# Adaptive-norm modulation in three column groups, laid beside other stages

**Profiler page.** The page is one execution under the profiler, slowest core; times in us unless marked ns, Lnnn a source line. Parts: engine busy times, 40 slices in busy tenths (PEclk is TensorE's granted clock), DMA queues, the critical chain, the costliest instruction groups (busy, mean ns, idle before and its releaser), DMA issues. The chain is left out here.

```text
span 4334.9 us, 61183 instructions
## 1 busy us (share of the span) xinstructions
PE 3734.7 (86%) x23175; PEld 3059.2 (71%) x23175; DVE 1608.8 (37%) x2578; ACT 1225.2 (28%) x2108; POOL 1127.5 (26%) x688
## 2 busy tenths in 40 slices
PE   8689999796899999976989987688599449999996
PEld 1358888773499998976989973344355349998995
DVE  0226556435321122114014439688544451122112
ACT  1314444413222322324222220233222212322332
POOL 0010000010244554442110017233200024554552
PEclk9799999997899999997999998799699669999998
DMA  6200000126688888852212239333433438788875
GB/s 238 80 14 10 8 10 9 44 78 228 234 299 302 283 281 298 300 175 74 74 51 82 78 103 385 141 131 131 182 138 121 170 110 302 273 291 299 297 267 209
DMA packets 354968, 736.79 MB, mean 170 GB/s; under 512 B 24381, under 2 KB 82194, under 8 KB 342226
## 3 DMA queue, kind: packets, MB, share of 16 engines
q1 hardware_dynamic: 316016, 629.03, 40.3%
q0 software_dynamic: 25504, 73.15, 5.9%
q10 hardware_dynamic: 13378, 33.69, 2.0%
HBM read 636.83 MB, written 98.99 MB: 170 GB/s over the span
## 5 line engine op out<-in xcount | busy, mean ns | idle before, releaser
L1401 POOL TENSOR_TENSOR moe_wd_lo<-moe_wd,moe_wd_hi 128x2048 fp32r<-128x2048 f32 x128 | 575.1, 4526 | 13.4 <-ACT moe_wd_hi L1499 12.8
L1460 PE MATMUL banks<-moe_xT,mix_wg 128*128 128x144 f32 x4096 | 522.3, 288 | 3.3 <-ACT moe_xT L1493 3.3
L1460 PEld LDWEIGHTS banks<-moe_xT,mix_wg 128*128 128x128 f32 x4096 | 514.8, 191 | 6.8 <-issue 4.1
L1460 PE MATMUL banks<-moe_xT,mix_wu 128*128 128x144 f32 x4096 | 517.4, 286 | 0.0
L1460 PEld LDWEIGHTS banks<-moe_xT,mix_wu 128*128 128x128 f32 x4096 | 508.2, 190 | 0.0
L1559 DVE TENSOR_TENSOR moe_hid_p<-moe_sg,banks 128x96 f32<-128x96 f32 (+1 forms) x96 | 23.4, 244 | 885.5 <-ACT moe_sg L1515 885.5
L1499 ACT CAST moe_wd_hi<-moe_wd 128x2048 fp32r<-128x2048 f32 x128 | 236.5, 1896 | 35.1 <-DMA moe_wd<-in_moe_w_down 34.8
L1391 POOL DMA_INDIRECT res<-moe_sg,moe_id_s x32 | 51.8, 1619 | 710.3 <-DVE moe_sg L1577 710.3
L97 PE MATMUL banks<-moe_wd_hi,moe_hid_hi 128*128 128x512 f32 x512 | 205.7, 402 | 0.0
L97 PE MATMUL banks<-h_hi,conv_w_hi 128*128 128x384 f32 x576 | 195.5, 339 | 11.6 <-DVE conv_w_lo L1966 10.8
L98 PE MATMUL banks<-moe_wd_lo,moe_hid_hi 128*128 128x512 f32 x512 | 202.6, 396 | 0.0
(11 more groups left out here) (380 smaller groups left out, 7605.2 us busy)
## 6 DMA issues: line engine op xcount, KB each, us to landing
mix_wg<-in_moe_w_gate SPq DMA_DIRECT2D x64, 2048.0 KB, 7.9
mix_wu<-in_moe_w_up SPq DMA_DIRECT2D x64, 2048.0 KB, 12.8
moe_wd<-in_moe_w_down SPq DMA_DIRECT2D x64, 2048.0 KB, 15.2
start_m_w<-in_w_mod SPq DMA_DIRECT2D x12, 2048.0 KB, 8.8
topk_m_w<-in_w_mod SPq DMA_DIRECT2D x12, 2048.0 KB, 10.3
states_x<-d_xs SPq DMA_DIRECT2D x18, 1024.0 KB, 9.9
d_hin<-states_h ACTq DMA_DIRECT2D x18, 1024.0 KB, 8.8
ssd_hin<-d_hin SPq DMA_DIRECT2D x18, 1024.0 KB, 9.7
```

The costliest lines, as they stand in the source:

```text
L1401: pool.tensor_tensor(wd_lo[:, half, ks], wd[:, half, ks], wd_hi[:, half, ks].bitcast(F32), ALU.subtract).then_inc(dlo_ok, 1)
L1460: last = pe.matmul(PS[:, bank, CAP * (f - a):CAP * (f - a + 1)], w[:, f // 4, k, P * (f % 4):P * (f % 4) + P], xT[:, k, :], start=(k == 0) ...
```

**Timings so far.**

| | before |
|---|---|
| median of 3 runs | 4339.77 us |
| profiled execution | 4336.56 us, span 4334.9 us |
| TensorE busy | 3734.7 us (86%) |
| VectorE busy | 1608.8 us (37%) |
| ScalarE busy | 1225.2 us (28%) |
| GpSimd busy | 1127.5 us (26%) |
| mean DMA rate | 170 GB/s |

**Computes.**

```python
mods = silu(cond) @ w_mod[l] + b_mod[l]          # cond = c_ctx (context rows) or c (sample rows); w_mod[l]: 1024 x 6144, f32
sh1, sc1, g1, sh2, sc2, g2 = split(mods, 6)      # 1024 columns each; l = 0, 1
h = rms_norm(x, norm1_g[l]) * (1 + sc1) + sh1    # x: 128 context rows, 1024 sample rows, width 1024
x = x + g1 * mixer(h)                            # l = 0: latent attention; l = 1: bidirectional Mamba-2
h = rms_norm(x, norm2_g[l]) * (1 + sc2) + sh2
x = x + g2 * expert_choice_moe(h)                # 16 experts, the rows with the highest affinity
y = rms_norm(x, final_norm_g)
```

**Patch.**

`Modulation` now works on groups of 2048 columns of `w_mod` (shift 1 and scale 1; gate 1 and shift 2; scale 2 and gate 2). Each load is a slab of 128 rows by 2048 columns (1 MB) into a ring of four. Four matmuls of 512 columns, on four groups of 32 array columns, write 32 partitions each of one bank; the condition matrix is padded with zeros to 32 columns. ScalarE copies the bank out, four 128x128 transposes turn it, and one VectorE addition with the bias gives the 16 columns. In layer 0 the first two groups are computed in the first stage together with the first norm, and the third at the end of "proj". In layer 1 the first two groups stay in "topk0" and the third is in the layer's first norm. The gate rows are built at the start of each output projection, from the columns.

```diff
@@ class Modulation @@
-    CH = 6 * D // 512
-    def __init__(self, st, g, io, l):
-        self.w = st.sb("m_w", [P, 4, KD, 512])
...
+    R = 4
+    ROWS, COLS = 7, 6
+    def __init__(self, st, g, io, l, groups, ring=4):
+        self.g, self.io, self.l, self.groups, self.R = g, io, l, groups, ring
+        self.w = st.sb("m_w", [P, ring, 4, 512])
+        self.row = st.sb("m_row", [P, 512])
+        self.w_in = [st.sem(f"m_w_in{i}") for i in range(ring)]
         self.row_mm, self.row_ok = st.sem("m_row_mm"), st.sem("m_row_ok")
+        self.col_mm, self.col_ok, self.done = st.sem("m_col_mm"), st.sem("m_col_ok"), st.sem("m_done")
     def sync(self, sp):
+        for n in range(KD * len(self.groups)):
+            i, k = self.groups[n // KD], n % KD
+            if n >= self.R:
+                sp.wait_ge(self.row_mm, n - self.R + 1)
+            sp.dma_start(self.w[:, n % self.R].rearrange("p u n -> p (u n)"),
+                         self.io["w_mod"][self.l, P * k:P * k + P, 2048 * i:2048 * i + 2048]).then_inc(self.w_in[n % self.R], 16)
+    def tensor(self, pe, at, k0=0, k1=KD):
+        PS, g = self.g.PS, self.g
+        for k in range(k0, k1):
+            n = KD * at + k
+            if k == 0 and at:
+                pe.wait_ge(self.row_ok, at)
+            pe.wait_ge(self.w_in[n % self.R], 16 * (n // self.R) + 16)
             for u in range(4):
+                last = pe.matmul(PS[32 * u:32 * u + 32, self.ROWS, :], g.cond[:, k], self.w[:, n % self.R, u], start=(k == 0),
+                                 stop=(k == KD - 1))
+            last.then_inc(self.row_mm, 1)
+    def turn(self, pe, at):
         PS, g = self.g.PS, self.g
+        pe.wait_ge(self.row_ok, at + 1)
+        if at:
+            pe.wait_ge(self.col_ok, at)
+        for m in range(4):
+            last = pe.transpose(PS[:, self.COLS, P * m:P * m + P], self.row[:, P * m:P * m + P], g.ident[:])
+        last.then_inc(self.col_mm, 1)
+    def scalar(self, act, at):
+        act.wait_ge(self.row_mm, KD * at + KD)
+        if at:
+            act.wait_ge(self.col_mm, at)
+        act.copy(self.row[:], self.g.PS[:, self.ROWS, :]).then_inc(self.row_ok, 1)
+    def vector(self, dve, at):
         PS, g, l = self.g.PS, self.g, self.l
+        i = self.groups[at]
+        dve.wait_ge(self.col_mm, at + 1)
+        bias = g.bcol[:, 48 * l + 16 * i:48 * l + 16 * i + 16].rearrange("p (u m) -> p m u", u=4)
+        dve.tensor_tensor(g.modc[:, l, 16 * i:16 * i + 16, :].rearrange("p (u m) c -> p m u c", u=4),
+                          PS[:, self.COLS, :].rearrange("p (m u r) -> p m u r", u=4, r=32)[:, :, :, 0:2],
+                          bias.unsqueeze(3).to_broadcast([P, 4, 4, 2]), ALU.add).then_inc(self.col_ok, 1)
+        dve.wait_ge(self.col_ok, at + 1)
+        w, at_g = ((0, V_N1), (1, V_N2))[i > 0]
+        for b0, b1, j in ((0, 1, 0), (1, NB, 1)):
+            nb = b1 - b0
+            if i != 2:
+                m0 = (0, 24)[i]
+                dve.tensor_copy(g.shift[:, l, w, :, b0:b1],
+                                g.modc[:, l, m0:m0 + 8, j:j + 1].to_broadcast([P, KD, nb])).then_inc(self.done, 1)
+            if i != 1:
+                m0 = (8, None, 32)[i]
                 dve.scalar_tensor_tensor(
                     out=g.gain[:, l, w, :, b0:b1],
+                    in0=g.modc[:, l, m0:m0 + 8, j:j + 1].to_broadcast([P, KD, nb]), scalar=1.0,
+                    in1=g.vcol[:, at_g + 8 * l:at_g + 8 * l + 8].unsqueeze(2).to_broadcast([P, KD, nb]),
                     op0=ALU.add, op1=ALU.mult).then_inc(self.done, 1)
...
+def start(nc, g, io, hT):
     with Stage(nc, "start") as st:
         rows_a = st.sb("rows_a", [2 * 48, P])
         rows_b = st.sb("rows_b", [V_ALL, P])
         rows_c = st.sb("rows_c", [MC, 3 * P])
+        x = st.sb("x", [P, NB, D])
+        ssq = st.sb("ssq", [P, NB])
+        root = st.sb("root", [P, NB])
+        rstd = st.sb("rstd", [P, NB])
+        xn = st.sb("xn", [P, 3, D])
         small, made = st.sem("small"), st.sem("made")
-        turned, cols, cond_ok = st.sem("turned"), st.sem("cols"), st.sem("cond_ok")
-        mod = Modulation(st, g, io, 0)
+        turned_s, cols, cond_ok = st.sem("turned_s"), st.sem("cols"), st.sem("cond_ok")
+        x_in = [st.sem(f"x_in{i}") for i in range(3)]
+        sq, ms, rt, rs, xn_ok = st.sem("sq"), st.sem("ms"), st.sem("rt"), st.sem("rs"), st.sem("xn_ok")
+        turned, ev_a, ev_d = st.sem("turned"), st.sem("ev_a"), st.sem("ev_d")
+        mod = Modulation(st, g, io, 0, [0, 1])
         PS = g.PS
+        def out_cols(i, u):
+            return bass.ds(i * 3 * P + u * P, P)
         with nc.Block(no_gpsimd_drain=True) as block:
             @block.sync
             def _(sp):
-                sp.wait_ge(small, 16 * 10)
                 mod.sync(sp)
             @block.scalar
@@ -269,12 +246,32 @@
                     act.dma_start(rows_b[at:at + rows.shape[0], :], rows).then_inc(small, 16)
                 act.dma_start(rows_b[V_CTX:V_CTX + KD, :], io["c_ctx"].rearrange("(m p) -> m p", p=P)).then_inc(small, 16)
                 act.dma_start(rows_c[:], io["ssm_conv_w"][0].rearrange("(m p) j -> m (p j)", p=P)).then_inc(small, 16)
-                act.wait_ge(small, 16 * 10)
-                act.wait_ge(cols, 5)
+                act.dma_start(x[:, 0], io["x_prompt"][0]).then_inc(x_in[0], 16)
+                for i in range(3):
+                    b0 = max(1, 3 * i)
+                    act.dma_start(x[:, b0:3 * i + 3], io["x_sample"][0].rearrange("(b p) d -> p b d", p=P)[:, b0 - 1:3 * i + 2]
+                                  ).then_inc(x_in[i], 16)
+                act.wait_ge(cols, 6)
                 act.activation(g.cond[:, :, 0], g.vcol[:, V_CTX:V_CTX + KD], ACT.Silu).then_inc(cond_ok, 1)
                 act.activation(g.cond[:, :, 1], g.vcol[:, V_C:V_C + KD], ACT.Silu).then_inc(cond_ok, 1)
-                mod.scalar(act)
+                for b in range(NB):
+                    if b % 3 == 0:
+                        act.wait_ge(x_in[b // 3], 32 if b == 0 else 16)
+                    if b:
+                        act.wait_ge(sq, b)
+                    act.activation(xn[:, 0], x[:, b], ACT.Square, accum_out=ssq[:, b:b + 1]).then_inc(sq, 1)
+                act.wait_ge(ms, 1)
+                act.activation(root[:], ssq[:], ACT.Sqrt).then_inc(rt, 1)
+                mod.scalar(act, 0)
+                act.wait_ge(mod.done, 4)
+                with act.Fori(0, 3) as i:
+                    for u in range(3):
+                        act.wait_ge(turned, 3 * i + u + 1)
+                        for k in range(4, KD):
+                            act.activation(hT[:, k, out_cols(i, u)], PS[:, 2 * u + 1, P * (k - 4):P * (k - 3)], ACT.Identity,
+                                           scale=g.gain[:, 0, 0, k, bass.ds(3 * i + u, 1)],
+                                           bias=g.shift[:, 0, 0, k, bass.ds(3 * i + u, 1)]).then_inc(ev_a, 1)
+                mod.scalar(act, 1)
             @block.gpsimd
             def _(pool):
@@ -299,23 +296,72 @@
             def _(pe):
                 pe.wait_ge(small, 16 * 10)
                 pe.wait_ge(made, 3)
-                pe.transpose(PS[:, 0, 0:96], rows_a[:], g.ident[0:96, 0:96]).then_inc(turned, 1)
-                pe.transpose(PS[:, 1, 0:V_ALL], rows_b[:], g.ident[0:V_ALL, 0:V_ALL]).then_inc(turned, 1)
+                pe.transpose(PS[:, 1, 0:V_ALL], rows_b[:], g.ident[0:V_ALL, 0:V_ALL]).then_inc(turned_s, 1)
+                pe.transpose(PS[:, 0, 0:96], rows_a[:], g.ident[0:96, 0:96]).then_inc(turned_s, 1)
                 for j in range(3):
-                    pe.transpose(PS[:, 2 + j, 0:MC], rows_c[:, j:3 * P:3], g.ident[0:MC, 0:MC]).then_inc(turned, 1)
-                pe.wait_ge(cols, 5)
+                    pe.transpose(PS[:, 2 + j, 0:MC], rows_c[:, j:3 * P:3], g.ident[0:MC, 0:MC]).then_inc(turned_s, 1)
+                pe.wait_ge(cols, 6)
                 pe.wait_ge(cond_ok, 2)
-                mod.tensor(pe)
+                mod.tensor(pe, 0)
+                def turn_block(i, u):
+                    pe.wait_ge(xn_ok, 3 * i + u + 1)
+                    pe.wait_ge(ev_a, 12 * i)
+                    pe.wait_ge(ev_d, 12 * i)
+                    for k in range(KD):
+                        last = pe.transpose(PS[:, 2 * u + k // 4, P * (k % 4):P * (k % 4) + P], xn[:, u, P * k:P * k + P], g.ident[:])
+                    last.then_inc(turned, 1)
+                for u in range(3):
+                    turn_block(0, u)
+                mod.turn(pe, 0)
+                for i, k0, k1 in ((1, 0, 3), (2, 3, 6)):
+                    mod.tensor(pe, 1, k0, k1)
+                    for u in range(3):
+                        turn_block(i, u)
+                mod.tensor(pe, 1, 6, KD)
+                mod.turn(pe, 1)
             @block.vector
             def _(dve):
-                dve.wait_ge(turned, 5)
+                dve.memset(g.cond[:], 0.0).then_inc(cols, 1)
+                dve.wait_ge(turned_s, 1)
```

(112 more changed lines are left out.)

10 lines of the change are left out of this document (removed).

**Effect.** Faster: a run takes 2.5% less time than it did.

The changed kernel takes 4231.51 us (median of 4 runs, 4227.73 to 4234.74); the kernel before took 4339.36 us beside it. The ratio is 0.9751, with a 95% interval of 0.9734 to 0.9768: 107.9 us less, 2.5%.

The account below looks back on a forecast made before the run. With column groups, DMA alone was taken to set the first stage's pace at 375 GB/s. The terms -97 - 29 + 12 + 5 + 3 gave -106 us: 4234 us, range 4218 to 4256.

Parts of the forecast that it names:

- First stage: Kernel start to projections: loads alone set the pace, 57 us plus about 7, so projections begin near 64 us, -97 us.
- Projections: End of layer 0's projections: the third modulation group's remaining loads need 11 us more; with the turn, +12 us.
- Top-k stage: Layer 0's top-k: both modulation groups fit below VectorE's own picking, which ends at 1119.36, so about -29 us.
- First norm of layer 1: Third group of layer 1 sits in this norm; x and the ring's 4.2 MB share the DMA, +5 us.
- Slower clock: No place named: the clock is slower after longer idle time, +3 us.
- The other side: Strongest rival: four groups run one after another and loads shared with x halve; about 4350 us; slower given 0.02.
- The feared halving: Part of the strongest rival: loads shared with x fall to half their rate; with serial groups, gives back all.

**Why the prediction was right.**

**The main cause.** 84.3 of the 105.4 us come from the beginning of the kernel, where modulation, first norm and projections took 288.6 us and now take 204.3. Three steps can be told apart, because the kernel was also timed with only some of them. (1) Column groups, with 1 MB slabs loaded from the first microsecond, and the gate rows moved out: with the old order kept (all three groups, then the norm), the norm starts at 75.6 instead of 118.4 us, -42.8 us. TensorE had been busy for 86.8 us with the modulation matmuls; four of them on four column groups now take 0.93 us a step, against 3.50 us when they share one. Some 8 of the 42.8 us are the gate rows: building them held the old stage from 109.64 us to its end at 118.39, and the output projections that build them now took no longer. The forecast's sum for the first stage has no term for them. (2) The norm inside the same stage: with all three groups still in it, modulation and norm together take 89.6 instead of 119.2 us, -29.6 us. (3) The third group moved under the end of the projections: -21.0 us in the first stage, +8.9 us there, -12.0 us. The other large part, -31.4 us in the top-k stage, is that the modulation, with the gate rows behind it, went from longer than VectorE's picking to shorter.

The column groups, worth 41.1 us over the whole kernel, are the largest part that was timed alone, yet not a condition for the rest: with the four matmuls of a step on one column group, everything else as changed, the kernel took 4272.58 us, 41.1 us above the changed one and still 67.7 us under the one before.

The Trainium skill, page "TensorEngine Tiling (Array Packing)", section "Theoretical Speedup", gives up to 4x for a dimension of at most 32. The trace nearly agrees: 3.50 us a step on one column group and 0.93 us on four, 3.8 times.

**First stage, forecast -97 us, measured -93.0.** The forecast took 57 us for the total of the loads at 375 GB/s and 7 us for start and tail. The step that failed is its reason: that the total of the loads alone sets the pace. They end the first group, but from 40 to 60 us the DMA is busy for 0.68 of the time. x shared the DMA with slabs that were asked for first, and its last third came at 35.5 us; squares and factors follow it, the transposes begin at 41.6 us, and from there three rounds of transposes and evacuations, with the second group between them, take 27.0 us. With x loaded first and the same bytes, the transposes began at 37.4 us, right behind the first group's last slab, took 26.6 us to the end, and the projections began 4.6 us earlier; the same first stage differed by up to 1.9 us between runs, so of the 4.6 us the size is uncertain. What sets the end is thus the arrival of x and the first group, followed by the norm's own work, and not the sum of all loads. That 57 + 7 us came near 41.6 + 27.0 us is luck.

**Projections, forecast +12 us, measured +8.7.** The delay of the last transposes was sized rightly: they come 131.5 us into the stage instead of 119.9, +11.6 us. What I left out is that the old stage had a tail behind them: its next stage began 7.1 us after the transposes started, now it begins 4.2 us after, as GpSimd's rounding work, which ended the old stage (until 288.0 us), is over at 195.0 us, while TensorE waits for slabs.

**Top-k stage, forecast -29 us, measured -31.4.** Right in mechanism: VectorE's own picking sets the end, and the modulation ends below it. What frees the stage is the smaller TensorE work, by either way, with the gate rows (5.8 us of TensorE behind the old modulation) out of it each time: two groups on one column group (as slow as before, a third less of them) give 78.1 us, three groups on four column groups 78.2 us, the changed kernel 77.8. Moving the third group out was therefore not needed for this stage, but only if each group has its own bank: with one bank, the second turn waited 27.05 us for an addition queued behind the picking, and the stage took 96.7 us.

**First norm of layer 1, forecast +5 us, measured +7.6.** The four slabs ahead of the norm's transposes delay them by 6.7 us (27.5 against 20.8 us into the stage). With the third group out of this stage it takes 56.4 us, as before the change. That kernel, with all of layer 1's modulation in the top-k stage and a bank for each group, took 4226.46 us. It was timed apart from the changed one (4231.51 us), and the intervals of their ratios to the kernel before overlap, so the 5 us between the medians are not shown, only the 7.2 us between the stages.

**Slower clock, forecast +3 us.** It came, and about in that size. In the first group, eight records took 1.94 us at a granted clock of 0.50, which is 1.2 GHz, after waits of 1.8 to 3.5 us; there a slab came only every 3.7 to 3.9 us, so this cost nothing. But the clock was still at 0.50 when the transposes of x began, and those stand in the chain that ends the stage: the 24 of the first round took 5.38 us, against 2.84 us for the 24 of the last round at 1.00, 2.5 us more. In the first norm of layer 1 a step right ahead of the transposes took 1.93 us at 0.50, about 0.9 us more than a single step at full clock. By the Trainium skill, page "TensorE: Matmul & The Clock Gate", section "HAM oscillation — how this bites in real kernels", work that is shorter than the wait for its next load starts slow every time, and that costs time. The trace agrees for the last four steps of the first group, with these 1.94 us, and only in part in the top-k stage, where four of the 13 steps that waited for a slab took 1.06 or 1.07 us.

**The other side.** The four groups running one after another would have given back 41 us, measured, and not the whole gain. The feared halving of the loads that share the DMA with x did not appear: from 20 to 40 us the DMA moved 419 GB/s.

**What stays open.** The second norms, which the change does not touch, took 2.7 and 3.5 us longer. One stretch of the first of them, before and then after:

```profile
1024.00:1034.00 10.00, 10.00 (x78) 10.00 (x77) 5.88 (x15) 5.23 (x14) 0.00 (x0) 0.83 0.40 157
```

```profile
938.00:948.00 10.00, 10.00 (x51) 10.00 (x51) 3.86 (x11) 2.54 (x8) 0.00 (x0) 0.52 0.39 157
```

It is TensorE at a clock of 0.52 instead of 0.83 in the same part of the stage, with 51 instead of 78 matmuls done in the 10 us. Together the two norms took 6.2 us that the forecast had no term for. In the changed kernel and in all six made from it for this study the first of these stages took 63.2 to 63.6 us against 60.5 before, so it is no accident of one run; what brings the clock down was not found. Nor was the moving of the gate rows timed alone.

**What to carry to other kernels.**

A product with few output rows fills TensorE's time, not its array: put independent column pieces on separate column groups, and then ask again what the stage waits for, since the limit moves, here to the loads and then to the norm. A load-bound stage is a good host for latency-bound work such as a norm, but ask for the norm's small input before the big stream. A ring deep enough that the stream doesn't stop while TensorE serves the guest may help too; only a ring of four was timed. One shared bank between engines ties their program orders together: a cheap result queued behind long work on the other engine stalled TensorE for 27 us.

**What the runs showed of the hardware.**

Four f32 matmuls of 128x32 by 512 columns on four column groups ran at once: three steps took 2.78 us, 0.93 us a step for all four, against 10.49 us, 3.50 us a step, on one column group, both at a clock of 1.00.

The granted clock of the profile doesn't show the slow beginning of a run: with x loaded first, four steps from 18.27 us on took 1.93 to 1.94 us each under a clock of 1.00, the time that a step takes at 0.50 later, and the fifth took 1.74 us.

Loads asked for on two engines' queues share the DMA: x, 4.7 MB, asked for from 5.5 us on while slabs were queued, was complete near 35.5 us; asked for first, it was there at 12.91 us and later whenever ScalarE was ready for it. The ten small loads, which used to be there at 6.34 us, came at 12.16 us once slabs were asked for ahead of them. The DMA was full meanwhile (share 1.01 from 5 to 15 us), so no time of loading was lost by it.
